# Another queue for the decay rows, five buffers for w_ada, and a new order of products in an encoder block

## The diff under test

The request for the decay rows moves from SyncE to ScalarE, three slots ahead. The steps that make `cs_s` of the next tile are taken in slots 0 and 1 rather than 0, 1 and 2. w_ada has five buffers instead of three, two of them in `RR`, whose clearing moves behind their use. In the forward loop the logits and the transposes of `h2` no longer stand in the middle of the products for v and u but behind them, and on ScalarE the copy of the transposed rows stands behind u's gelu. In the experts H is split into halves, with T and A between them, and ScalarE takes the copy of T ahead of the silu.

```diff
@@ -158,7 +158,7 @@
 
     d_c0, d_c1, d_c2, d_sel, d_winx = dsig("d_c0"), dsig("d_c1"), dsig("d_c2"), dsig("d_sel"), dsig("d_winx")
-    d_ada = [dsig("d_ada%d" % i) for i in range(3)]
+    d_ada = [dsig("d_ada%d" % i) for i in range(5)]
     d_xin = [dsig("d_xin%d" % i) for i in range(5)]
     d_hTst, d_cs, d_wo, d_modr, d_tok0 = dsig("d_hTst"), dsig("d_cs"), dsig("d_wo"), dsig("d_modr"), dsig("d_tok0")
@@ -289,6 +289,7 @@
     dws, gT, RR, Ef, yt, xs, Bt = [dw0, dw1], [gT0, gT1], [RR0, RR1], [Ef0, Ef1], [yt0, yt1], [xs0, xs1, xs2], [Bt0, Bt1]
     crf = flat(carry)
+    wads = [flat(t).bitcast(F32)[:, 0:2048] for t in pres + RR]
 
 
@@ -624,8 +625,6 @@
                     pe_state(e, b)
                 if s == 1 and u + 1 < NT:
-                    pe_cum(e, u + 1)
-                if s == 2 and u + 1 < NT:
                     pe_dtT(e, u + 1)
                 if b + 1 < NCH:
@@ -636,6 +635,8 @@
                 if more:
                     pe_proj(e, u + 2, 3 * s + 1)
+                if s == 0 and u + 1 < NT:
+                    pe_cum(e, u + 1)
                 if b + 1 < NCH:
                     pe_decay(e, b + 1, 2)
@@ -719,6 +720,16 @@
         e.wait_ge(*v_car[b - 1])
         e.activation(out=cbk[b % 2][:], in_=crf, func=AF.Copy).then_inc(*a_cbk.up(b))
+
+    def act_rr(e, b):
+
+        c = NCH - 1 - b
+        if b > 1:
+            e.wait_ge(*p_dec[b - 2, 3, 1])
+        else:
+            e.wait_ge(*g_pro["RR", b % 2])
+        e.wait_ge(*d_cs[b // 4])
+        e.dma_start(out=RR[b % 2][48:51, :, :], in_=cs_d[c].rearrange("(d a h) l -> a d (h l)", d=2, a=3)).then_inc(*d_rr[b % 2].up(b))
 
     def act_backward(e):
@@ -745,9 +756,12 @@
             if j in (5, 7, 9, 11):
                 act_square(e, 2, (j - 5) // 2)
+        act_rr(e, 0)
+        act_rr(e, 1)
         for q in range(4):
             act_decay(e, 0, q, 0)
             act_decay(e, 0, q, 1)
+        act_rr(e, 2)
         for u in range(NT):
             for i, j in enumerate([8, 9, 10, 11, 0, 1, 2, 3, 4, 5, 6, 7]):
@@ -775,8 +789,6 @@
                     act_decay(e, b + 1, 0, 0)
                     act_decay(e, b + 1, 0, 1)
-                if s == 1 and u + 1 < NT:
-                    act_dtexps(e, u + 1)
                 if s > 0 and more:
                     act_pre(e, u + 2, 3 * s)
@@ -787,10 +799,14 @@
                 if u + 3 < NT:
                     act_square(e, u + 3, s)
+                if s == 0 and u + 1 < NT:
+                    act_dtexps(e, u + 1)
                 if nxt:
                     for q in (2, 3):
                         act_decay(e, b + 1, q, 0)
                         act_decay(e, b + 1, q, 1)
+                if b + 3 < NCH:
+                    act_rr(e, b + 3)
                 if more:
                     act_pre(e, u + 2, 3 * s + 2)
@@ -900,7 +916,7 @@
             e.wait_ge(*p_dec[4 * u - 5, 3, 1])
         if u < 2:
-            e.wait_ge(*g_pro["gT"])
+            e.wait_ge(*g_pro["gT", 1])
         e.wait_ge(*p_dt[u, "trg"])
         e.tensor_copy(out=gT[u % 2][0:48].rearrange("p c l -> p (c l)"), in_=bank(k).bitcast(BF16)[0:48, 0:1024]).then_inc(*v_dt.up(u, "gT"))
@@ -1021,8 +1037,8 @@
         e.wait_ge(*a_pro["cact"])
         for k in range(8):
-            wv = pres[k % 3][:].rearrange("p a b -> p (a b)").bitcast(F32)[:, 0:2048]
-            e.wait_ge(*d_ada[k % 3][k])
+            wv = wads[k % 5]
+            e.wait_ge(*d_ada[k % 5][k])
             for n in range(2):
                 if k == 0:
@@ -1081,25 +1097,25 @@
                     dve_B(e, b + 1)
                     dve_xs(e, b + 1)
+                if s == 0 and u + 1 < NT:
+                    dve_dtda(e, u + 1)
                 if s == 1 and u + 1 < NT:
-                    dve_dtcs(e, u + 1)
-                if s == 2 and u + 1 < NT:
                     dve_dtT(e, u + 1)
                 dve_yo(e, b)
                 dve_car(e, b)
-                if s == 0 and u + 1 < NT:
-                    dve_dtda(e, u + 1)
                 if s < 3:
                     dve_xw(e, b + 1)
                 dve_y(e, b)
+                if s == 0 and u + 1 < NT:
+                    dve_dtcs(e, u + 1)
                 if nxt:
                     dve_ef_add(e, b + 1, 0)
                     if s < 3:
                         dve_ef_mul(e, b + 1, 0)
+                if s == 0 and u + 1 < NT:
+                    dve_dtsplit(e, u + 1)
                 for job in jobs_of(u, s):
                     dve_job(e, job)
-                if s == 1 and u + 1 < NT:
-                    dve_dtsplit(e, u + 1)
                 if u + 3 < NT:
                     dve_xn(e, u + 3, s)
@@ -1155,11 +1171,13 @@
     def pool_backward(e):
         for i in range(2):
-            e.memset(RR[i][:].rearrange("p a b -> p (a b)").bitcast(F32), 0.0).then_inc(*g_pro.up("RR", i))
-            e.memset(gT[i][:].rearrange("p a b -> p (a b)").bitcast(F32), 0.0).then_inc(*(g_pro.up("gT") if i else g_pro.up("gT0")))
-        e.wait_ge(*v_pro["ada", 2, 0])
+            e.memset(gT[i][:].rearrange("p a b -> p (a b)").bitcast(F32), 0.0).then_inc(*g_pro.up("gT", i))
+        e.wait_ge(*v_pro["ada", 4, 0])
         for k in range(8):
             e.dma_start(out=winx[:, k, :], in_=w_in[k * 128:(k + 1) * 128, 3072:4640]).then_inc(*d_winx.up(k))
+        e.wait_ge(*v_pro["ada", 4, 1])
+        for i in range(2):
+            e.memset(RR[i][:].rearrange("p a b -> p (a b)").bitcast(F32), 0.0).then_inc(*g_pro.up("RR", i))
         e.wait_ge(*v_pro["half"])
         for u in range(3):
@@ -1225,15 +1243,6 @@
                 *(d_hTst.up(u) if c4 == 3 else d_hTst.up(u, c4)))
 
-    def sp_rr(e, b):
-        c = NCH - 1 - b
-        if b > 1:
-            e.wait_ge(*p_dec[b - 2, 3, 1])
-        else:
-            e.wait_ge(*g_pro["RR", b % 2])
-        e.wait_ge(*d_cs[b // 4])
-        e.dma_start(out=RR[b % 2][48:51, :, :], in_=cs_d[c].rearrange("(d a h) l -> a d (h l)", d=2, a=3)).then_inc(*d_rr[b % 2].up(b))
-
     def sp_cs(e, u):
         c0 = S // 128 - 4 - 4 * u
@@ -1296,18 +1305,16 @@
             e.dma_start(out=dst, in_=src).then_inc(*d_c1.up(*((0,) if i == 4 else ("part", i))))
         for k in range(8):
-            wv = pres[k % 3][:].rearrange("p a b -> p (a b)").bitcast(F32)[:, 0:2048]
-            if k > 2:
-                e.wait_ge(*v_pro["ada", k - 3, 1])
-            e.dma_start(out=wv, in_=w_ada[k * 128:(k + 1) * 128, 0:2048]).then_inc(*d_ada[k % 3].up(k))
-            if k == 2:
+            if k > 4:
+                e.wait_ge(*v_pro["ada", k - 5, 1])
+            e.dma_start(out=wads[k % 5], in_=w_ada[k * 128:(k + 1) * 128, 0:2048]).then_inc(*d_ada[k % 5].up(k))
+            if k == 4:
                 for i, (dst, src) in enumerate(((convw_t[:], convw[:, :, :]), (bxbc_t[:], bxbc[:, :]), (convb_t[:], convb[:, :]), (dsk_t[:], dskc[:, :]),
                                                 (tmp64[:], ssdv.partition_broadcast(128)), (dtb_bc[:], b_in[:, 4608:4640].partition_broadcast(128)))):
                     e.dma_start(out=dst, in_=src).then_inc(*d_c2.up(*((0,) if i == 5 else ("part", i))))
-            if k == 3:
                 sp_x(e, 4)
         sp_x(e, 5)
-        e.wait_ge(*g_pro["gT"])
+        e.wait_ge(*g_pro["RR", 1])
         for i in range(2):
             for d in range(2):
@@ -1322,8 +1329,6 @@
         sp_hT(e, 1)
         sp_cs(e, 0)
-        sp_rr(e, 0)
-        sp_rr(e, 1)
         for c4 in range(4):
             sp_after(e, ("x", 2, c4))
@@ -1338,10 +1343,8 @@
                 if s < 3:
                     sp_chunk(e, b + 1)
-                if s == 2 and u + 1 < NT:
+                if s == 1 and u + 1 < NT:
                     sp_cs(e, u + 1)
-                if b + 2 < NCH:
-                    sp_rr(e, b + 2)
                 if b == NCH - 4:
                     sp_early(e)
@@ -1417,10 +1420,6 @@
                 e.matmul(bank(k + n), lhsT=hTc[p % 3][:, kc, :], rhs=wz[:, kc, c0:c0 + 512], start=(kc == 0), stop=False)
             ins = e.matmul(bank(k + n), lhsT=e0[:], rhs=bias3[:, seg, n * 512:(n + 1) * 512], start=False, stop=True)
-            if n == 0 and seg == 1 and p >= 2:
-                pe_logits(e, p - 2)
-            if n == 0 and seg == 0 and p >= 1:
-                pe_trh(e, p - 1)
         ins.then_inc(*p_fpr.up(p, seg))
 
@@ -1532,7 +1531,7 @@
             if 0 < p < NCH:
                 pe_fproj(e, p, 1)
-            if p >= NCH:
+            if p >= 2:
                 pe_logits(e, p - 2)
             if 1 <= p <= NCH:
@@ -1552,6 +1551,7 @@
             if p == NCH:
                 pe_rank(e, NCH - 4, 3)
+            if 1 <= p <= NCH:
                 pe_trh(e, p - 1)
         pe_rank(e, LAST, 1)
@@ -1635,10 +1635,10 @@
             if p == NCH:
                 act_router(e, NCH - 4, 3)
+            if 0 < p < NCH:
+                act_gelu(e, p, 0)
             if p >= 1:
                 act_h2t(e, p - 1)
-            if 0 < p < NCH:
-                act_gelu(e, p, 0)
         act_router(e, LAST, 1)
 
```

(30 more changed lines are left out.)

## The program it belongs to

```python
D_MODEL = 1024; SEQ = 4096; chunk 128; 16 SSD heads of 64; 32 experts of width 256
mod = (silu(c) @ w_ada + b_ada)                       # six rows of 1024
h = rmsnorm(x, norm1_g) * (1.0 + scale1) + shift1
zg, z, xbc, dt_raw = jnp.split(h @ w_in + b_in, IN_SPLITS, axis=-1)
# gMLP: u, v = gelu(zg); out = u * (w_s @ layernorm(v) + b_s), then rmsnorm
# SSD: xbc = silu(conv5(xbc)); dt = softplus(dt_raw + bias)
a_cs = jnp.cumsum(jnp.moveaxis(da, 2, -1), axis=-1)   # da = dt * a, per chunk and head
seg = a_cs[..., :, None] - a_cs[..., None, :]
decay_in = jnp.exp(jnp.where(lower, seg, -jnp.inf))
y_diag = jnp.einsum('bclgn,bcsgn,bcgrls,bcsgrp->bclgrp', cc, bc, decay_in, xr)
# plus the carried state, forwards and backwards; y = rmsnorm((y_f + y_b + d_skip * xs) * silu(z))
x = x + gate1 * (mix @ w_out)
h = rmsnorm(x, norm2_g) * (1.0 + scale2) + shift2
x = x + gate2 * hier_moe(h, ...)   # top-1 of 4 groups, top-2 of its 8 experts:
                                   # a = silu(t @ w1[e]) * (t @ w3[e]); out += comb * (a @ w2[e])
return rmsnorm(x, final_g)
```

## Baseline

| | |
|---|---|
| time, median of 3 (lowest to highest) | 2281.59 us (2258.59 to 2314.3) |
| the profiled execution, its time | 2297.27 us |
| its span on the slowest core (all cores 2239.9 to 2295.7) | 2295.7 us |
| PE busy | 1635.8 us, 71% |
| DVE busy | 1369.8 us, 60% |
| ACT busy | 1014.1 us, 44% |
| POOL busy | 669.3 us, 29% |
| chain that ended last, by engine | PE 34%, DVE 16%, issue 16%, DMA 13%, POOL 8% |

### One profiled run, no edit

How to read it: one execution, slowest core, us unless ns; L and a number is a source line. 1 busy time by engine, 2 the same in 40 slices (tenths; PEclk the granted TensorE clock), 3 DMA queues, 4 the chain that set the end, 5 groups by cost and what they waited for, 6 DMA issues and landing times.

```text
span 2295.7 us, 35025 instructions; the slowest of 8 cores (2239.9 to 2295.7 us)
## 1 busy us (share of the span) xinstructions
PE 1635.8 (71%) x10115; PEld 812.9 (35%) x10115; DVE 1369.8 (60%) x2017; ACT 1014.1 (44%) x1610; POOL 669.3 (29%) x949
## 2 busy tenths in 40 slices
PE   0696786786885859888989889888736788788000
PEld 0443343443442324443434444444313344444000
DVE  2355666677566557667676776767525444444677
ACT  3364554554553535545555555554422233333122
POOL 2010011011001112232323333332243444543786
PEclk9998998998997979999999999999859999999555
DMA  9556767868639896599888898863157877765687
GB/s 239 148 113 168 178 176 180 205 160 189 156 88 206 182 223 156 125 109 149 148 133 143 125 146 136 143 136 76 42 177 264 259 256 245 255 225 163 190 261 270
DMA packets 186410, 398.28 MB, mean 173 GB/s; under 512 B 75989, under 2 KB 88026, under 8 KB 180850
## 3 DMA queue, kind: packets, MB, share of 16 engines
q1 hardware_dynamic: 140370, 248.69, 39.5%
q0 software_dynamic: 45856, 147.36, 32.1%
HBM read 450.95 MB, written 165.85 MB: 269 GB/s over the span
## 4 chain that ended last, share of the span: by engine, by line
PE 34%; DVE 16%; issue 16%; DMA 13%; POOL 8%; ACT 5%; SPq 5%; another core or an unknown queue 2%; DVEq 1%; POOLq 0%; ACTq 0%
PE PS L2140 6%; PE PS L417 5%; DMA RR<-cs_s 4%; PE PS L2160 4%; PE PS L472 3%; POOL yg L2321 3%; PE PS L1418 3%; SPq L1225 2%; PE PS L1505 2%; DMA wt<-wc_s,IDXW 2%; DMA pre<-w_ada 2%; DVE h L1723 2%; POOL sm L1923 2%; DVE xr L1713 1%
## 5 line engine op out<-in xcount | busy, mean ns | idle before, releaser
L1418 PE MATMUL PS<-wz,hTc 128*128 128x512 bf16 x1536 | 383.6, 395 | 4.0 <-DVE xr L1713 4.0
L1418 PEld LDWEIGHTS PS<-wz,hTc 128*128 128x128 bf16 x1536 | 150.8, 101 | 179.7 <-issue 32.3
L417 PE MATMUL PS<-hT,winx 128*128 128x512 bf16 x768 | 199.9, 412 | 18.4 <-ACT Ef L712 14.9
L2140 PE MATMUL PS<-wt,hsT 128*128 128x512 bf16 x760 | 192.2, 399 | 17.7 <-DMA wt<-wc_s,IDXW 12.4
L2229 DVE TENSOR_TENSOR yst<-PS,gate_bc 128x1024 bf16<-128x1024 f32 x95 | 116.4, 1225 | 122.4 <-PE PS L2160 114.1
L521 PE MATMUL PS<-RR,gT 128*128 128x512 bf16 x256 | 104.3, 408 | 89.6 <-DMA RR<-cs_s 81.7
L2267 POOL DMA_INDIRECT wt<-wc_s,IDXW x95 | 94.7, 997 | 198.0 <-PE PS L2160 165.8
L2160 PE MATMUL PS<-wt,aT 128*128 128x512 bf16 x380 | 102.9, 395 | 64.7 <-DVE aT L2220 48.9
L1921 POOL TENSOR_SCALAR sm<-sm 128x1 f32<-128x1 f32 (+1 forms) x96 | 22.4, 233 | 426.7 <-ACT junk L1604 192.0
L2186 ACT ACTIVATE hsT<-PS 128x1024 bf16<-128x1024 bf16 x95 | 97.3, 1024 | 87.0 <-PE PS L2130 45.2
L2193 ACT ACTIVATE s<-PS 128x256 bf16<-128x256 f32 x95 | 36.5, 384 | 209.0 <-PE PS L2140 126.9
(11 more groups left out here) (294 smaller groups left out, 3634.8 us busy)
## 6 DMA issues: line engine op xcount, KB each, us to landing
wc_s<-w13p POOLq DMA_DIRECT2D x64, 512.0 KB
ys_s<-yst SPq DMA_DIRECT2D x95, 256.0 KB
xin<-x SPq DMA_DIRECT2D x32, 512.0 KB, 6.5
xin<-w_ada SPq DMA_DIRECT2D x32, 512.0 KB, 5.6
wc_s<-w2p POOLq DMA_DIRECT2D x32, 512.0 KB
xr<-x SPq DMA_DIRECT2D x32, 512.0 KB
x_s<-xr SPq DMA_DIRECT2D x32, 512.0 KB
xc<-x_s SPq DMA_DIRECT2D x32, 512.0 KB
```

What stands on the lines that cost most here:

```text
L417: ins = e.matmul(bank(b), lhsT=winx[:, k, j * 128:(j + 1) * 128], rhs=hT[:, k, :], start=(k == 0), stop=(k == 7))
L1418: e.matmul(bank(k + n), lhsT=hTc[p % 3][:, kc, :], rhs=wz[:, kc, c0:c0 + 512], start=(kc == 0), stop=False)
L2140: ins = e.matmul(bank(k), lhsT=hsT[i % 3][:, kc, :], rhs=wt[i % NSTR][:, kc * 512:(kc + 1) * 512], start=(kc == 0), stop=(kc == 7))
```

## Timing with the edit

New time over old: 0.9732, so faster.

The changed kernel takes 2217.74 us against 2281.59 us, medians of five executions each; the ratio is 0.9732 with a 95% interval of 0.9683 to 0.978, about 64 us less. The rows of the changed kernel come from core 3, since cores 0 and 1 of its profiled execution (2271.08 us; spans 2182.3 to 2269.5 us) took more time than the other six in the forward loop (825 and 831 us) and in the experts (409 and 418 us).

A forecast was written before the change was run, and what follows sets the result against it. TensorE was taken as nearest a limit in sweep and forward loop, neither full, and DMA as binding the prologue; 45 + 35 + 10 + 5 = 95 us off 2281.6 us gave about 2190 us, range 2130 to 2250 us.

The forecast's parts named there:

- The wait for the decay rows: Backward sweep: rows asked for earlier by ScalarE, with sooner step sizes, recover 45 us of TensorE's 81.7 us wait.
- What was lost on the way: Backward sweep: the part of the 81.7 us not counted in the 45 becomes waits for same-slot VectorE and ScalarE work.
- The strongest way to the other side: Backward sweep: step sizes land late, ScalarE's evictions stop in each of seven tiles, and time ends at about 2300 us.
- The product for u as cover for the normed rows: Forward loop: nine matmuls cover the 58.2 us wait for VectorE; 35 us counted, as the yT wait will grow.
- The experts: Experts: half a product more of cover for the 48.9 us wait for aT takes perhaps 10 us.
- The buffers for w_ada: Prologue: deeper buffers shift bytes of a stretch that is full of DMA, for 5 us.

## Looking back

### Why the prediction was right in its time and wrong in several of its steps

The forecast was 95 us less in four terms; measured were 64 us less, within the range. The main cause of the measured gain is the backward sweep, 718.2 to 670.4 us as the median of the cores: with the prologue and the sweep changed alone the kernel took 2227.4 us, ratio 0.978, against 0.973 with everything. Nearly all of the missing 31 us is the forward loop, counted at 35 us and worth 2 to 4.

The wait for the decay rows (counted 45 us). The size was right: the sweep became 48 us shorter. The reason given was half wrong. The prediction put the wait down to the request's place in SyncE's queue. With the request moved to ScalarE and nothing else, the sweep took 723.4 us instead of 718.2: the third chunk of each tile no longer waited, but the first chunk of the next one waited 66 us in all, because its rows are read back from memory that is written in slot 2. With the steps a slot sooner and the request left with SyncE, the sweep took 684.6 us, 34 us less. Both together give 48 us. The queue is thus worth nothing alone and 13 to 18 us once the steps are early (683.4 to 670.4 us, and 684.6 to the 666.2 us of the kernel with prologue and sweep changed). The time between successive products for y, the result of a chunk, shows why. With the rows on ScalarE, moving the steps made the time from the first to the second chunk of a tile 4.2 us longer, that from the second to the third 4.5 us shorter, and took 7.6 us off the time from the third to the fourth, nearly the 8.3 us (66.3 / 8) of the wait for the next tile's first chunk.

What was lost on the way (36.7 of 81.7 us, said to become waits for other work of the same slot). This step was wrong in the main, and that 45 met 48 is partly luck. The strongest way to the other side, ScalarE held by step sizes that land late, did occur in the changed kernel, though not in each of the seven tiles. Once per core, at about 650 us, ScalarE waited for a store that took 16 to 23 us to land (19.0 us on core 3, with 12.78 us of waiting) before it could ask for rows that were needed two slots later, and TensorE waited 10.1 to 21.0 us behind it. With one to three shorter waits that makes 15 to 25 us per core. On the four cores with complete records the sweep went from 717.2 to 663.5 us in the mean. TensorE's wait for the rows fell by 71 us, its waits for ScalarE's copy `scT`, behind which this hold appears, grew by 17 us, and all other waits by about 10 us. The rest is busy time: the same products took 551 us instead of 561, at a granted clock of 0.95 to 0.96 where it was 0.89 to 0.91. No run holds the clock apart, so its share is not shown. A request for that one chunk that comes a slot later was not run either.

The product for u as cover for the normed rows (counted 35 us). This step failed by the most. The fairest pair is the changed kernel with the forward loop of before and the changed kernel with the rows asked for by SyncE. By the first and the last transpose of `h2`, the normed rows, the loop went from 803.2 to 797.0 us between them, but about 2 us of that come from where these transposes stand; by products that kept their place it gave 2.3 us (770.2 to 767.9) and 4.4 us (809.3 to 804.9). With the forward loop of before put back the waits of before came back. The wait for `h` did shrink, by 38 us (57.5 to 19.6). The prediction expected the wait for `yT` to take the rest, and that grew by only 2 us. The takers were two waits that had been small: the logits' wait for ScalarE's copy of the transposed rows grew by 20 us, and the wait for the bank, a part of TensorE's output memory, that VectorE's copy of the logits (`lgt`) frees by 12 us. With the copy put ahead of the gelu again, the first of them was gone, the second was 44.8 us, and the loop took 803.8 us. On VectorE `lgt` stands behind a product `gt` that needs the gelu of u, so the chain gelu of u, `gt`, `lgt`, next bank holds the loop there, and the wait changes its name with each reordering. Between the first and the last output product TensorE's idle time fell by 11.5 us (102.5 to 91.0), 4 of them in the four waits named here and 7 in two small ones for VectorE's `xr` and `cyf`, while its busy time for the same products rose by 6 us (707.4 to 713.7). Why it rose is open.

The experts (counted 10 us). The kernel before had 397.7 us in its profile, but its first die took some 20 to 35 us longer there than the second, so it is left out. Three other kernels with the experts of before had 381.1, 385.9 and 385.1 us, the four with the first product in halves 374.6, 382.0, 377.6 and 373.8 us: 384.0 against 377.0 in the mean, about 7 us, with cores that differ by 10 to 20 us. The size was near, but the reason, half a product more of cover for the wait for `aT`, is not borne out. That wait went from medians of 14 to 15 us to 10 to 13 us, and the wait for the expert weights `wt` from 33 to 37 us to 45 to 49 us, so TensorE's idle time in the stretch did not fall (57 to 62 us, then 60 to 65 us). What fell is its busy time, from 324 to 327 us to 315 to 317 us, and why was not tested. Of the 48.9 us that were to be covered in part, most belonged to the first die of the one profile of before; its second die had 11 to 17 us. No run changed the experts alone, so this term is read from stretches and not shown by a ratio.

The buffers for w_ada (counted 5 us). The first projection starts at 70.3 us instead of 75.8 and at about 69 us in the other kernels with five buffers, against 73.1 and 73.7 us with three: 4 to 6 us. The reason fits too, the bytes only moved. The chain that ended last in the first 82 us of the kernel before, on core 0, and in the first 72 us of the changed kernel, on core 3 (start, us, what):

```profile
20.09 27.05 DMA pre<-w_ada
...
49.85 15.21 DMA pre<-w_ada
```

```profile
7.27 19.06 DMA RR<-w_ada
...
32.35 36.55 DMA winx<-w_in
69.14 3.15 PE PS L418 x7
```

Where the chain of before waited for w_ada until 65 us, this one ends with 36.55 us of waiting for w_in; the first 70 us have a DMA share of 0.96.

The four terms as measured are 48 + 3 + 7 + 5 = 63 us, against 64 us of the medians.

### What to carry to other kernels

A wait for data that passes through memory has two ends, when it was stored and when it was asked for; look up which one is late for each use, since mending one alone can leave the total as it is. Work that is moved into a stretch where its engine stands still anyway is nearly free (0.8 us against 4.2 us here), so it pays to move a chain and a wait onto each other. When a wait is covered in a loop whose engines feed one another in program order, follow the next consumer of each bank before counting on it: here a cover of 38 us of wait brought 2 to 4 us. A request that must itself wait holds everything behind it on its engine: asked for no sooner than its data is sure to have landed, it costs 0.24 us, and asked for too soon it cost 10 to 21 us here. And measure a loop by an instruction that keeps its place in both orders.

### What the runs showed that was not expected

Four stores on SyncE's list held it for 10.7 us (the single ones 0.5 to 8.4 us, median 0.74 us), so a cheap request behind them was late by that much, although a request took a median of only 0.27 us.

In the experts of the kernel before, the four cores of the first die waited 48 to 51 us for `aT` and those of the second 11 to 17 us, with the same program; in the other profiles of this case this is seen on single pairs of cores (80 and 92 us on two cores of the kernel with the queue changed alone). In the stretch looked at, on core 0 of the kernel before, ScalarE and VectorE both resumed at 1914.9 us, after 4.95 and 3.51 us of idle time, and TensorE waited 2.99 us for them. What stopped them was not found.
